# Hybrid decoder block on 8 cores: W_o casts in 16 pieces, W_o loads released by GLU steps, FFN loads gated

## The chip, the cores and the metric

The kernel runs on the 8 cores of one Trainium2 chip. Each core computes one of the 8 sequences of the batch, with its own copy of all weights in memory; the cores exchange nothing. The time is the device time in microseconds of the slowest core, as the median of several runs.

## What is computed

Per sequence: 2048 tokens, width 2048. The mixer has two halves of 1024 columns, attention and a state-space model (SSM); a SwiGLU feed-forward network (FFN) of width 5632 follows.

```python
xn = rms_norm(x, g_pre_mix)
q, k, v, u = split(xn @ w_in, [1024, 1280, 1536])          # 2048 x 2560
attn = sliding_window_attention(rotary(q), rotary(k), v, sinks)   # window 128, 16 query heads, 4 kv heads
y = s5_ssm(u, a_re, a_im, log_dt, b_re, b_im, c_re, c_im, d_skip)  # 64 groups of 16 channels, 64 complex states
z = gelu(y)
ssm = z * sigmoid(z @ w_glu + b_glu)                        # GLU, w_glu 1024 x 1024
mix = concat([rms_norm(attn), rms_norm(ssm)]) @ w_o         # 2048 x 2048
h = x + rms_norm(mix, g_post_mix)
hid = silu(rms_norm(h) @ w_gate) * (rms_norm(h) @ w_up)     # 2048 x 5632
out = h + rms_norm(hid @ w_down, g_post_ffn)
```

## The kernel before, in words

**Order of the work.** The kernel text does not run in its own order. Every operation is recorded in a list (`Prog.record`, `Prog.dma`) with a priority `P.prio`, and `Prog.schedule` lays the list out by a model of durations: for each of five engines (tensor, vector, scalar, gpsimd, sync) it takes, of the operations whose inputs are ready in the model, the one of lowest priority number. What comes out is one fixed order for each engine; on the chip each engine goes through its own order and waits, at each instruction, for the semaphores of what that instruction depends on. An instruction that waits holds all behind it on its engine. All instructions are emitted from one line (L430 before, L433 in the changed kernel), so rows of the profile are told apart by their tiles. Two queues carry the transfers: those with a cast from f32 to bf16, and other loads of weights, are issued on POOL (q="gpsimd"); plain copies and DMA transposes are issued on SP (q="sync").

**Stages.** (1) x is normalised and transposed to `xnT`; `proj_u` projects u in two halves of 16 steps (`ws`, eviction into `ust` on ACT), which go to DRAM (`uscr`). (2) 32 steps `ssm_pair(q)` run the SSM; every fourth begins with eight loads of 64 KB into `uring` and ends with eight stores of `zst` into `zscr`. A table for each step is computed on ACT and POOL (`ytmp`, `ktmp`), and `prep` makes the matrices. The projections of v, k and q fill TensorE between (`wh`, weights cast by POOL loads; rotary on DVE and POOL). (3) `zconv` loads z back (`zraw`) and applies GELU. (4) `glu` is 32 steps of 8 matmuls (512 columns each) with the weights `wglu[0]`, `wglu[1]`, ACT's tanh, and a DVE product into `M1`; the first `LOOK` = 6 of the 16 tiles of attention run beside it. (5) `oproj(tt)` multiplies one tile of 128 tokens by W_o, in PSUM banks 0 and 1, with the other ten tiles of attention between, in banks 2 to 7; it adds x, stores h (`hscr`), normalises (`hn`) and transposes into `hnT` on SP. (6) The FFN: `gate_up(0)`, `down(0)`, `gate_up(1)`, `down(1)`, each for half of the tokens. `unit` is one of 44 steps of a `gate_up`: a load of 1 MB (in bf16) into `raw`, five sums of 128x1024 on DVE into `wsm`, and seven `product`s of 8 matmuls of 512 columns.

**An attention tile** is, four times: scores on TensorE, maximum on DVE, exp on ACT into one of three `Pb`, two AFFINE_SELECT on POOL, a DMA transpose into `PT` on SP, and the product with v (`v1`, PT) on TensorE. At its end a normalised row block `anb` is made on POOL and transposed into `qT`, which `oproj` reads.

**The transfers that the change touches.** `cast_wo(k)` (k = 0..7) casts 256 rows of W_o from f32 into the DRAM scratch `woscr`; it waits for the eight `zscr` stores of block k. `load_wo(k)` loads them into `Wo[k]` (1 MB); it waits for the cast and for the memory of its slot only. `wglu[0]` and `wglu[1]` are cast on the way in. `unit` loads `raw` as soon as the slot is free; two slots are used in turn, and the first, third, fifth... unit of the first `gate_up` use raw.146, the others raw.147. `pbk` gives products the PSUM banks in turn, from bank 0. The loop at the end of `build_nc` puts the ten later attention tiles between the `oproj`s so that the last two `oproj`s have none ahead of them.

## Time and profile before

| | |
|---|---|
| time, median of 3 runs | 2639.48 us (2635.19 to 2640.18) |
| the profiled execution | 2639.14 us |
| its span on the slowest core (core 3) | 2637.6 us |
| spans of the 8 cores | 2611.4 to 2637.6 us |
| TensorE busy | 2446.0 us, 93% of the span |
| VectorE, ScalarE, GpSimd busy | 1521.8, 859.5, 616.8 us |
| mean granted TensorE clock, core 3 | 0.967 of full speed |

The profile is of one execution on the slowest core. Busy times are of the records of an engine; idle time stands with what ended it. The granted clock is the share of full speed that TensorE was given. In the rows "SPq" is the issue of a transfer on SP; "DMA a<-b" is the transfer itself.

### The profile page before, as it was taken

The numbers are of one execution on the slowest core, as the hardware profiler recorded it, in microseconds if no ns is written. First come the engines' busy times: TensorE is split into PE (matmuls) and PEld (weight loads), VectorE is DVE, ScalarE is ACT, GpSimd is POOL, SyncE is SP. The second block draws the span as 40 slices with busy tenths as digits, with TensorE's granted clock in tenths as the row PEclk, the third lists the DMA queues.
The fourth block names the chain that finished last, engine by engine and source line by source line (L and its number), as shares of the span: only waits on it lengthen the run. The fifth ranks groups of instructions, "written<-read, shape, count | busy, mean of one in ns | idle before, by whom it ended". The sixth has DMA issues, their size and how long they took to land.

```text
span 2637.6 us, 33838 instructions; the slowest of 8 cores (2611.4 to 2637.6 us)
## 1 busy us (share of the span) xinstructions
PE 2446.0 (93%) x12896; PEld 1202.8 (46%) x12896; DVE 1521.8 (58%) x2354; ACT 859.5 (33%) x1662; POOL 616.8 (23%) x696
## 2 busy tenths in 40 slices
PE   3798978957999789999999999999999999999998
PEld 2444747823444334444444444444444444444443
DVE  6746763738778668777777500006878877810003
ACT  7644433348566432232223100003222222200002
POOL 3235647734343201010101111100001010111112
PEclk9897979979999899999999999999999999999999
DMA  8477777465698898667676966549999967775457
GB/s 215 127 132 130 110 108 119 84 154 146 151 216 215 187 129 134 91 82 94 80 95 81 191 108 108 101 58 168 172 180 174 146 83 93 89 119 80 73 105 238
DMA packets 484573, 340.77 MB, mean 129 GB/s; under 512 B 181824, under 2 KB 448448, under 8 KB 475584
## 3 DMA queue, kind: packets, MB, share of 16 engines
q0 software_dynamic: 257424, 167.85, 47.4%
q1 hardware_dynamic: 226992, 170.77, 25.4%
q8 instruction: 106, 1.74, 0.3%
q14 instruction: 51, 0.42, 0.1%
HBM read 405.60 MB, written 62.91 MB: 178 GB/s over the span
## 4 chain that ended last, share of the span: by engine, by line
PE 77%; DMA 9%; DVE 6%; issue 3%; POOL 2%; ACT 2%; SPq 1%; POOLq 0%; DVEq 0%; ACTq 0%
PE ps L430 77%; DMA ws.6_48<-w_in 1%; DMA PT.125_167<-Pb.124_166 1%; DVE M1.2_44 L430 1%; SPq L430 1%; DMA raw.146_188<-w_gate 1%; DMA hnT.143_185<-hn.142_184 1%; DMA zraw.108_150<-zscr 1%; DMA raw.148_190<-w_up 1%; DMA uring.89_131<-uscr 1%; DVE hn.142_184 L430 0%; DMA raw.147_189<-w_up 0%; DMA kT.4_46<-qr.84_126 0%; DVE TT.50_92 L430 0%; DVE ast.26_68 L430 0%
## 5 line engine op out<-in xcount | busy, mean ns | idle before, releaser
L430 DVE TENSOR_TENSOR hf.234_276<-ps,gpo.189_231 128x512 f32<-128x512 f32 x16 | 11.1, 691 | 243.4 <-ACT junk.144_186 L430 233.6
L430 ACT ACTIVATE junk.144_186<-ps 128x512 bf16<-128x512 f32 x48 | 28.6, 596 | 293.5 <-PE ps L430 287.4
L430 PE MATMUL ps<-hnT.143_185,wsm.150_192 128*128 128x512 bf16 x528 | 121.1, 379 | 0.3 <-DVE wsm.150_192 L430 0.3
L430 PE MATMUL ps<-hnT.143_185,wsm.152_194 128*128 128x512 bf16 x528 | 121.1, 379 | 0.0
L430 PE MATMUL ps<-hnT.143_185,wsm.151_193 128*128 128x512 bf16 x528 | 121.1, 379 | 0.0
L430 PE MATMUL ps<-hnT.143_185,wsm.153_195 128*128 128x512 bf16 x528 | 121.1, 379 | 0.0
L430 ACT ACTIVATE ps<-ps 128x512 f32<-128x512 f32 x32 | 18.6, 582 | 296.2 <-DVE ev.175_217 L430 138.5
L430 DVE TENSOR_TENSOR wsm.153_195<-raw.149_191 128x1024 bf16<-128x1024 bf16 x110 | 68.5, 685 | 70.8 <-DMA raw.149_191<-w_gate 68.3
L430 DVE TENSOR_TENSOR wsm.152_194<-raw.148_190 128x1024 bf16<-128x1024 bf16 x110 | 69.9, 684 | 31.1 <-DMA raw.148_190<-w_up 31.1
L430 POOL DMA_DIRECT2D raw.148_190<-w_up x22 | 25.2, 1145 | 261.2 <-PE ps L430 125.6
L430 POOL DMA_DIRECT2D raw.146_188<-w_gate x22 | 25.2, 1144 | 252.8 <-PE ps L430 197.3
L430 POOL DMA_DIRECT2D raw.149_191<-w_gate x22 | 25.1, 1141 | 249.6 <-PE ps L430 107.8
L430 PEld LDWEIGHTS ps<-hnT.143_185,wsm.150_192 128*128 128x128 bf16 x528 | 51.6, 98 | 62.9 <-issue 1.0
L430 PEld LDWEIGHTS ps<-hnT.143_185,wsm.151_193 128*128 128x128 bf16 x528 | 51.7, 98 | 62.3
L430 PEld LDWEIGHTS ps<-hnT.143_185,wsm.152_194 128*128 128x128 bf16 x528 | 51.7, 98 | 62.3
L430 PEld LDWEIGHTS ps<-hnT.143_185,wsm.153_195 128*128 128x128 bf16 x528 | 51.7, 98 | 62.3
L430 POOL DMA_DIRECT2D raw.147_189<-w_up x22 | 25.3, 1149 | 230.7 <-DVE wsm.150_192 L430 120.4
L430 DVE TENSOR_TENSOR wsm.150_192<-raw.146_188 128x1024 bf16<-128x1024 bf16 x110 | 68.6, 685 | 18.0 <-DMA raw.146_188<-w_gate 17.8
L430 DVE TENSOR_TENSOR wsm.151_193<-raw.147_189 128x1024 bf16<-128x1024 bf16 x110 | 68.6, 684 | 4.3 <-DMA raw.147_189<-w_up 4.2
L430 PE MATMUL ps<-wh.9_51,xnT.1_43 128*128 128x256 bf16 x512 | 67.3, 291 | 0.6 <-ACT rr.79_121 L430 0.6
L430 DVE TENSOR_REDUCE ast.26_68<-ps 128x1 f32<-128x1024 f32 x32 | 39.0, 1219 | 46.9 <-PE ps L430 38.2
L430 PE MATMUL ps<-wh.10_52,xnT.1_43 128*128 128x256 bf16 x512 | 64.2, 283 | 0.0
(1348 smaller groups left out, 6271.3 us busy)
## 6 DMA issues: line engine op xcount, KB each, us to landing
raw.146_188<-w_gate POOLq DMA_DIRECT2D x22, 1024.0 KB, 9.5
raw.147_189<-w_up POOLq DMA_DIRECT2D x22, 1024.0 KB, 9.3
raw.149_191<-w_gate POOLq DMA_DIRECT2D x22, 1024.0 KB, 12.4
raw.148_190<-w_up POOLq DMA_DIRECT2D x22, 1024.0 KB, 12.7
woscr<-w_o POOLq DMA_DIRECT2D x8, 1024.0 KB, 11.9
xr.137_179<-x SPq DMA_DIRECT2D x8, 1024.0 KB, 6.7
xr.138_180<-x SPq DMA_DIRECT2D x8, 1024.0 KB, 6.7
hscr<-xr.137_179 SPq DMA_DIRECT2D x8, 1024.0 KB, 4.7
```

The source lines that it names most:

```text
L430: inst = getattr(eng, m)(*a, **kw)
```

## The change

The diff, whole but for what only repeats. In words: the W_o casts become 16 pieces of 128 rows. Pieces 0 to 7 (k = 0..3) wait for evictions 17, 19, ... 31 of the 32 of `proj_u`, pieces 8 to 15 for the last operation of `ssm_pair(1)`, `ssm_pair(5)`, ... `ssm_pair(29)`; none waits for `zscr` any more. The upper half of w_glu is cast into a DRAM scratch in four pieces behind `ssm_pair(4)`, (12), (20), (28), and `wglu[1]` is loaded from there as bf16. `load_wo(k)` waits for the tanh of GLU step 3k. `lat` adds to the landing time in the model alone. The third unit's load waits for the transpose of the last `hn` tile; the first two are modelled as landing 12 us later, so that what needs them is ordered later. Products start with bank 2. The ten later attention tiles are placed so that the last three `oproj`s have none ahead of them.

```diff
--- before.py
+++ after.py
@@ -249,7 +249,7 @@
                 op.aset = (0, 6)
         return op
 
-    def dma(self, out, in_, q="sync", rk=(), wk=(), cast=False, **kw):
+    def dma(self, out, in_, q="sync", rk=(), wk=(), after=(), lat=0.0, **kw):
         op = self.begin(q)
         op.dma = True
         kw = dict(kw, out=out, in_=in_)
@@ -257,6 +257,9 @@
         self.track(op, (), kw, "dma")
         self.touch(op, [("d", k) for k in rk], 0xFF, False)
         self.touch(op, [("d", k) for k in wk], 0xFF, True)
+        for d in after:
+            self._dep(op, d, True)
+        op.lat = lat
         nb = max(ap_bytes(out), ap_bytes(in_))
         tr = kw.get("transpose")
         op.dur = (1.2 if tr else 0.57) if q == "sync" else 1.1
@@ -333,13 +336,13 @@
                         sw_free += op.nb
                     else:
                         hw_free = b + op.nb
-                    op.fin = hw_free + 1.4
+                    op.fin = hw_free + 1.4 + op.lat
                 else:
                     b = max(sw_free, s + op.dur)
                     sw_free = b + op.nb
                     if hw_free > b:
                         sw_free += 0.5 * min(hw_free - b, op.nb)
-                    op.fin = sw_free + 1.9
+                    op.fin = sw_free + 1.9 + op.lat
             else:
                 op.fin = s + op.dur + (0.06 if e == "tensor" else 0.03)
             left -= 1
@@ -767,6 +770,8 @@
             pj[0] += 1
             return bk
 
+        usteps = []
+
         def proj_u(h):
             sl = ws[h % 2]
             for tb in range(4):
@@ -776,8 +781,8 @@
                         for c in range(16):
                             T.matmul(ps[:, bk, :], lhsT=sl[:, c, blk * 128:(blk + 1) * 128],
                                      rhs=xnT[:, c, tb * 512:(tb + 1) * 512], start=(c == 0), stop=(c == 15))
-                    A.activation(out=ust[:, blk, :, tb * 64:(tb + 1) * 64],
-                                 in_=ps[:, bk, :].rearrange("p (c j) -> p j c", j=8), func=AF.Copy)
+                    usteps.append(A.activation(out=ust[:, blk, :, tb * 64:(tb + 1) * 64],
+                                               in_=ps[:, bk, :].rearrange("p (c j) -> p j c", j=8), func=AF.Copy))
             for blk in range(4):
                 c0 = (4 * h + blk) * 128
                 P.dma(uscr[:, c0:c0 + 128, :].rearrange("j p c -> p j c"), ust[:, blk, :, :], wk=[("u", 4 * h + blk)])
@@ -941,6 +946,8 @@
                     A.activation(out=zT[h][:, b, :].rearrange("p (c j) -> p c j", j=8),
                                  in_=ps[:, bk:bk + 2, :].rearrange("p a (j c) -> p c (a j)", c=128), func=AF.Gelu_apprx_tanh)
 
+        gsteps = []
+
         def glu():
             n = 0
             for tb in range(4):
@@ -955,7 +962,7 @@
                         for c in range(8):
                             T.matmul(ps[:, bk, :], lhsT=wglu[c // 4][:, c % 4, e8 * 128:(e8 + 1) * 128], rhs=zt[:, c, zs],
                                      start=(c == 0), stop=(c == 7))
-                    A.activation(out=sg, in_=ps[:, bk, :], func=AF.Tanh, scale=0.5, bias=hb[:, e8:e8 + 1])
+                    gsteps.append(A.activation(out=sg, in_=ps[:, bk, :], func=AF.Tanh, scale=0.5, bias=hb[:, e8:e8 + 1]))
                     V.scalar_tensor_tensor(out=M1[:, e8, ts_], in0=sg, scalar=1.0, in1=zt[:, e8, zs], op0=ALU.add,
                                            op1=ALU.mult)
                     if e8 % 4 == 0:
@@ -1034,13 +1041,15 @@
         hnT = sb("hnT", 32 * KB, [128, 16, 2048], BF16)
         w_o_v = w_o.rearrange("(c p) n -> p c n", p=128)
 
+        glscr = dscr("glscr", [128, 4, 1024], BF16)
+        w_glu_v = w_glu.rearrange("(c p) n -> p c n", p=128)
         woscr = dscr("woscr", [8, 128, 2, 2048], BF16)
 
-        def cast_wo(k):
-            P.dma(woscr[k], w_o_v[:, 2 * k:2 * k + 2, :], q="gpsimd", rk=[("z", k, j) for j in range(8)], wk=[("wo", k)])
+        def cast_wo(k, i, op):
+            P.dma(woscr[k, :, i, :], w_o_v[:, 2 * k + i, :], q="gpsimd", after=(op,), wk=[("wo", k, i)])
 
         def load_wo(k):
-            P.dma(Wo[k][:, :, :], woscr[k], q="gpsimd", rk=[("wo", k)])
+            P.dma(Wo[k][:, :, :], woscr[k], q="gpsimd", rk=[("wo", k, i) for i in range(2)], after=(gsteps[3 * k],), lat=6.0)
 
         junk = [sb("junk", CO + 4096 + 1024 * i, [128, 512], BF16) for i in range(2)]
 
@@ -1068,7 +1077,7 @@
             A.activation(out=hn[:, :], in_=xr[:, :], func=AF.Square, scale=1.0 / math.sqrt(D), accum_out=m2)
             rstd(r2, m2)
             V.scalar_tensor_tensor(out=hn[:, :], in0=xr[:, :], scalar=r2, in1=gpf[:, :], op0=ALU.mult, op1=ALU.mult)
-            P.dma(hnT[:, :, tsl], hn[:, :], transpose=True)
+            P.dma(hnT[:, :, tsl], hn[:, :], transpose=True, wk=[("hn", tt)])
 
 
         HT = 32 * KB
@@ -1125,7 +1134,7 @@
             half(b12, b12, b22, ALU.subtract)
             half(n3, b11, b22, ALU.add)
 
-        pbk = [0]
+        pbk = [2]
 
         def product(lhs, rhs):
             bk = pbk[0] % 8
@@ -1138,7 +1147,8 @@
         def unit(blk, u, w_v, s):
             par = (u + blk) % 2
             r, m = raw[blk][par], wsm[blk][par]
-            P.dma(r[:, :, :], w_v[:, :, s * 256:(s + 1) * 256], q="gpsimd", wk=[("gu", blk, u)])
+            P.dma(r[:, :, :], w_v[:, :, s * 256:(s + 1) * 256], q="gpsimd", wk=[("gu", blk, u)],
+                  rk=[("hn", 15)] if blk == 0 and u == 2 else (), lat=12.0 if blk == 0 and u < 2 else 0.0)
             a11, a21 = r[:, 0:8, 0:128], r[:, 0:8, 128:256]
             a12, a22 = r[:, 8:16, 0:128], r[:, 8:16, 128:256]
             V.tensor_tensor(out=m[:, 0, :, :], in0=a11, in1=a22, op=ALU.add)
@@ -1274,9 +1284,15 @@
         for q in range(32):
             P.prio = 10.0 + q
             ssm_pair(q)
+            P.prio = 60.0 + q
+            if q % 4 == 1:
+                cast_wo(4 + q // 8, q // 4 % 2, P.ops[-1])
             if q % 4 == 3:
-                P.prio = 60.0 + q
-                cast_wo(q // 4)
+                P.prio = 20.0
+                cast_wo(q // 8, q // 4 % 2, usteps[16 + q // 2])
+            if q % 8 == 4:
+                i = q // 8
+                P.dma(glscr[:, i, :], w_glu_v[:, 4 + i, :], q="gpsimd", after=(P.ops[-1],), wk=[("gl", i)])
             if q % 4 == 3 and q < 20:
                 P.prio = q - 4.0
                 prep(q // 4 + 3)
@@ -1309,8 +1325,8 @@
                 proj_t("q", wq[a], 4 + 2 * a, tt, (0, 1, 4)[(2 * tt + a) % 3], 2 * tt + a)
         P.prio = 255.0
         wgv = w_glu.rearrange("(c p) n -> p c n", p=128)
-        for i in (0, 1):
-            P.dma(wglu[i][:, :, :], wgv[:, 4 * i:4 * i + 4, :], q="gpsimd")
+        P.dma(wglu[0][:, :, :], wgv[:, 0:4, :], q="gpsimd")
+        P.dma(wglu[1][:, :, :], glscr, q="gpsimd", rk=[("gl", i) for i in range(4)])
         P.prio = 238.0
         P.dma(gat[:, :], gvecs[4:5, 0:1024].partition_broadcast(128))
         P.exp0 = True
@@ -1327,7 +1343,7 @@
         P.dma(gpf[:, :], gvecs[2:3, :].partition_broadcast(128))
         for tt in range(NT):
             P.prio = 510.0 + 10 * tt - ADV
-            for at in range(min(NT, LOOK + (NT - LOOK) * tt // (NT - 2)), min(NT, LOOK + (NT - LOOK) * (tt + 1) // (NT - 2))):
+            for at in range(min(NT, LOOK + (NT - LOOK) * tt // (NT - 3)), min(NT, LOOK + (NT - LOOK) * (tt + 1) // (NT - 3))):
                 attention(at)
             P.prio = 515.0 + 10 * tt
             oproj(tt)
```

**POOL, where the GLU begins.** `Pb` belongs to an attention tile (AFFINE_SELECT), `anb` is a tile's result, `sqb` a square of the GLU. Before:

```order
L430 DMA wglu.113_155<-w_glu 128x4x1024
L430 DMA Wo.129_171<-woscr 128x4096
L430 DMA Wo.130_172<-woscr 128x4096
L430 AFFINE_SELECT Pb.124_166<-Pb.124_166 128x4x128 x2
L430 DMA Wo.131_173<-woscr 128x4096
L430 TENSOR_TENSOR anb.128_170<-attn.127_169,gat.13_55 128x1024
L430 AFFINE_SELECT Pb.122_164<-Pb.122_164 128x4x128 x2
L430 DMA Wo.132_174<-woscr 128x4096
L430 AFFINE_SELECT Pb.123_165<-Pb.123_165 128x4x128 x2
L430 DMA Wo.133_175<-woscr 128x4096
L430 DMA Wo.134_176<-woscr 128x4096
L430 TENSOR_TENSOR sqb.118_160<-M1.2_44 128x512
```

In the changed kernel:

```order
L433 DMA wglu.113_155<-glscr 128x4096
L433 AFFINE_SELECT Pb.124_166<-Pb.124_166 128x4x128 x2
L433 TENSOR_TENSOR anb.128_170<-attn.127_169,gat.13_55 128x1024
L433 AFFINE_SELECT Pb.122_164<-Pb.122_164 128x4x128 x2
L433 DMA Wo.129_171<-woscr 128x4096
L433 TENSOR_TENSOR sqb.118_160<-M1.2_44 128x512
L433 AFFINE_SELECT Pb.123_165<-Pb.123_165 128x4x128 x2
L433 DMA Wo.130_172<-woscr 128x4096
L433 AFFINE_SELECT Pb.124_166<-Pb.124_166 128x4x128 x2
L433 TENSOR_TENSOR sqb.118_160<-M1.2_44 128x512
L433 DMA Wo.131_173<-woscr 128x4096
L433 AFFINE_SELECT Pb.122_164<-Pb.122_164 128x4x128 x2
```

The first six W_o loads stood in a row with four attention operations between them and ahead of the first `sqb`; now each stands behind operations of the GLU or attention, with its wait for a GLU step.

**POOL, at the first steps of the SSM.** `ytmp` and `ktmp` are the tables of `ssm_pair`, `wh` the weights of v and k. Before:

```order
L430 TENSOR_TENSOR ytmp.95_137<-ytmp.95_137,ktmp.97_139 128x256
L430 DMA wh.8_50<-w_in 128x16x256
L430 DMA wh.9_51<-w_in 128x16x256
L430 TENSOR_SCALAR ktmp.96_138<-ytmp.94_136 128x256
L430 TENSOR_TENSOR ytmp.94_136<-ytmp.94_136,ktmp.96_138 128x256
L430 TENSOR_SCALAR ktmp.97_139<-ytmp.95_137 128x256
```

In the changed kernel:

```order
L433 TENSOR_TENSOR ytmp.95_137<-ytmp.95_137,ktmp.97_139 128x256
L433 DMA woscr<-w_o 128x2048
L433 DMA wh.8_50<-w_in 128x16x256
L433 DMA wh.9_51<-w_in 128x16x256
L433 TENSOR_SCALAR ktmp.96_138<-ytmp.94_136 128x256
L433 DMA woscr<-w_o 128x2048
L433 TENSOR_TENSOR ytmp.94_136<-ytmp.94_136,ktmp.96_138 128x256
L433 DMA woscr<-w_o 128x2048
L433 TENSOR_SCALAR ktmp.97_139<-ytmp.95_137 128x256
L433 DMA woscr<-w_o 128x2048
L433 TENSOR_TENSOR ytmp.95_137<-ytmp.95_137,ktmp.97_139 128x256
```

Four pieces of the W_o cast stand among the first table operations, where none stood.

**DVE, where the first FFN load is needed.** `wsm` are sums of the loaded weights, `ast` and `attn` belong to attention, `Ab`, `xr`, `hn` and `stat` to `oproj`. Before:

```order
L430 RECIPROCAL ast.26_68<-ast.26_68 128x8
L430 TENSOR_TENSOR attn.127_169<-ps,ast.26_68 128x512
L430 TENSOR_TENSOR wsm.150_192<-raw.146_188 128x1024 x3
L430 SCALAR_TENSOR_TENSOR hn.142_184<-xr.137_179,stat.20_62,gpf.141_183 128x2048
L430 TENSOR_REDUCE ast.27_69<-ps 128x1
L430 TENSOR_TENSOR Ab.139_181<-ps,gpm.140_182 128x512
L430 TENSOR_SCALAR ast.27_69<-ast.27_69,ngs.21_63 128x1
L430 TENSOR_TENSOR Ab.139_181<-ps,gpm.140_182 128x512
L430 TENSOR_TENSOR ast.27_69<-sm.15_57,ast.27_69 128x8
```

In the changed kernel:

```order
L433 TENSOR_TENSOR ast.27_69<-sm.15_57,ast.27_69 128x8
L433 TENSOR_TENSOR attn.127_169<-ps,ast.27_69 128x512
L433 TENSOR_TENSOR Ab.139_181<-ps,gpm.140_182 128x512 x2
L433 TENSOR_TENSOR wsm.150_192<-raw.146_188 128x1024
L433 TENSOR_TENSOR Ab.139_181<-ps,gpm.140_182 128x512
L433 TENSOR_REDUCE stat.20_62<-stat.20_62 128x1
L433 TENSOR_TENSOR wsm.150_192<-raw.146_188 128x1024 x2
L433 SCALAR_TENSOR_TENSOR xr.137_179<-Ab.139_181,stat.20_62,xr.137_179 128x2048
L433 TENSOR_TENSOR ast.27_69<-ps,ast.27_69 128x8
L433 TENSOR_TENSOR Ab.139_181<-ps,gpm.140_182 128x512
```

Three sums stood ahead of a maximum (TENSOR_REDUCE) of an attention tile and of two `Ab`; now one and then two sums stand behind that maximum and between later `oproj` operations.

## Rows read from the trace of the kernel before

**Rows 1.** The page's first line.

```profile
span 2637.6 us, 33838 instructions; the slowest of 8 cores (2611.4 to 2637.6 us)
```

**Rows 2.** Windows: us, busy us (count) of each engine, granted clock, DMA share, GB/s.

```profile
130.00:230.00 100.00, 97.64 (x554) 48.03 (x552) 58.65 (x102) 49.34 (x114) 42.26 (x42) 0.97 0.70 124
...
320.00:370.00 50.00, 37.13 (x225) 21.82 (x224) 36.08 (x64) 20.55 (x56) 25.29 (x38) 0.73 0.65 108
...
528.00:558.00 30.00, 2.44 (x17) 1.21 (x18) 6.10 (x13) 7.40 (x10) 10.80 (x17) 0.54 0.96 270
...
558.00:643.00 85.00, 76.86 (x458) 35.63 (x459) 60.76 (x102) 69.64 (x103) 37.89 (x38) 0.98 0.41 82
...
858.00:985.00 127.00, 100.02 (x479) 43.61 (x479) 80.91 (x108) 47.78 (x99) 21.84 (x20) 0.91 0.87 158
```

**Rows 3.** Timeline of PE: start, us, engine, operation, count, idle before and releaser.

```profile
557.98 0.60 PE L430 MATMUL ps<-v1.5_47,PT.125_167 128*128 128x65 bf16 x8 [21.78 <-DMA PT.125_167<-Pb.124_166]
...
558.39 1.90 PE L430 MATMUL ps<-zT.110_152,wglu.112_154 128*128 128x512 bf16 x4
...
603.11 0.40 PE L430 MATMUL ps<-v1.5_47,PT.125_167 128*128 128x65 bf16 x8 [0.94 <-DMA PT.125_167<-Pb.123_165]
```

**Rows 4.** Timeline of POOL, W_o and w_glu loads.

```profile
528.88 0.81 POOL L430 DMA_DIRECT2D wglu.113_155<-w_glu  x1
...
548.19 0.53 POOL L430 DMA_DIRECT2D Wo.134_176<-woscr  x1 [7.54 <-DMA qT.3_45<-qr2.87_129]
```

**Rows 5.** Timeline of SP (issues), transposes of attention.

```profile
532.51 10.95 SPq L430 DMA_TRANSPOSE PT.125_167<-Pb.124_166  x1
...
596.22 1.22 SPq L430 DMA_TRANSPOSE PT.125_167<-Pb.123_165  x1
```

**Rows 6.** DMA issues: tile, queue, count, KB each, median us from issue to landing.

```profile
raw.146_188<-w_gate POOLq DMA_DIRECT2D x22, 1024.0 KB, 9.5
...
woscr<-w_o POOLq DMA_DIRECT2D x8, 1024.0 KB, 11.9
...
zscr<-zst.107_149 SPq DMA_DIRECT2D x64, 64.0 KB, 2.5
...
Wo.136_178<-woscr POOLq DMA_DIRECT2D x1, 1024.0 KB, 5.5
...
hnT.143_185<-hn.142_184 SPq DMA_TRANSPOSE x16, 3.8
```

**Rows 7.** Timeline of POOL, casts of W_o in the SSM.

```profile
341.77 0.69 POOL L430 DMA_DIRECT2D woscr<-w_o  x1 [1.44 <-DMA zscr<-zst.107_149]
...
405.31 0.66 POOL L430 DMA_DIRECT2D woscr<-w_o  x1 [3.55 <-DMA zscr<-zst.107_149]
```

**Rows 8.** Timeline of PE in the SSM.

```profile
356.81 0.64 PE L430 MATMUL ps<-uring.89_131,A1T.67_109 128*64 128x256 bf16 x4 [7.44 <-DMA uring.89_131<-uscr]
...
416.35 1.86 PE L430 MATMUL ps<-zraw.108_150,identb.16_58 128*128 128x256 bf16 x8 [5.76 <-DMA zraw.108_150<-zscr]
```

**Rows 9.** Timeline of DVE before the FFN.

```profile
887.97 1.90 DVE L430 TENSOR_TENSOR wsm.150_192<-raw.146_188 128x1024 bf16<-128x1024 bf16 x3 [7.70 <-DMA raw.146_188<-w_gate]
```

**Rows 10.** Timeline of PE, last `oproj`s and first units.

```profile
888.80 0.60 PE L430 MATMUL ps<-v1.5_47,PT.126_168 128*128 128x65 bf16 x8 [4.88 <-DMA PT.126_168<-Pb.123_165]
...
894.01 1.01 PE L430 MATMUL ps<-Wo.129_171,qT.3_45 128*128 128x512 bf16 x2 [4.61 <-DVE ast.27_69 L430]
...
924.86 0.59 PE L430 MATMUL ps<-Wo.129_171,qT.3_45 128*128 128x512 bf16 x2 [3.14 <-DMA qT.3_45<-anb.128_170]
...
965.30 3.57 PE L430 MATMUL ps<-xe.154_196,raw.146_188 128*128 128x512 bf16 x8 [5.06 <-DMA raw.146_188<-w_gate]
...
978.02 3.29 PE L430 MATMUL ps<-xe.155_197,wsm.150_192 128*128 128x512 bf16 x8 [2.91 <-DVE wsm.150_192 L430]
```

**Rows 11.** Timelines of SP and POOL at the last `hn`.

```profile
951.30 9.14 SPq L430 DMA_TRANSPOSE hnT.143_185<-hn.142_184  x1
...
948.57 1.14 POOL L430 DMA_DIRECT2D raw.146_188<-w_gate  x1 [22.22 <-PE ps L430]
```

## The prediction

> **What bounds the kernel now.** I read the page's first line first [rows 1]: 2637.6 us of span. The profiled execution took 2639.1 us, 1.5 us of it outside the span and 0.3 us under the median of 2639.48, so the sum below is made against 2639.1 and holds for the median too. TensorE is busy for 93% of the span, and from the second half of the mixer on it has nothing to wait for: inside the FFN no edit of this change can be worth anything. So I asked for windows of each stage [rows 2], and then, in the stages where TensorE is not full, for what ended its waits. Four places have it. In 528 to 558 it is busy for 2.4 of 30 us. In the GLU (558 to 643) it lacks 8 of 85. In 320 to 370 it lacks 13 of 50, and has a granted clock of 0.73. From 858 to 985, the way into the FFN, it lacks 27 of 127. TensorE's idle time in these places is the only thing that the change can remove, and the clock lost behind it.
>
> The waits themselves show transfers that hold up small ones. At 557.98 a product with v starts after 21.78 us of waiting for a transpose [rows 3]. That transpose kept SP for 10.95 us at 532.51, while one at 596.22 kept it for 1.22 [rows 5]. Ahead of the slow one POOL had issued the second w_glu load at 528.88, and then six loads of W_o up to 548.19 [rows 4]; the DMA share in that stretch is 0.96 and 270 GB/s move [rows 2].
>
> **Part A, W_o loads released by GLU steps, w_glu's upper half as bf16.** Now POOL holds only the w_glu load there. A load of 1 MB of bf16 lands in 5.5 us when nothing else is in flight, Wo.136 in [rows 6]. Issued at 528.88 with 0.81 us of issue it is there at 535.2, and in TensorE's new order the first GLU step stands ahead of the product with v that waited. In the old order that step starts at 558.39 [rows 3]. That is 23.2 us sooner; about 1 us of attention work (0.60 us for the product, as much for one group of scores) moves behind it, so 22.2 us.
>
> The eight W_o loads don't vanish, and six of them now fall into the GLU. What one does there is seen once: at 596.22 a transpose is issued with a load of W_o beside it, and the product that needs it starts at 603.11, 6.9 us later, after 0.94 us of waiting [rows 3, 5]. 6 x 0.94 = 5.6 us are given back. Bounds: nothing given back, if each load falls where TensorE has other work (-22), and 3.1 us for each (6.9 less the 3.8 that a transpose takes as a median [rows 6]), 18.6 us (-4). I take 5.6, since it is the one measured in this very stage. **A: -17.**
>
> Why should spacing help at all? The row says that the transpose issue is nine times as long with six loads queued as with one. The Trainium skill, "DMA: Bandwidth & Descriptors", section "Queues, rings and completion order", says that each DMA engine takes turns between the queues that have work, packet by packet. By that rule the depth of the other queue would not matter, only that it has work, and spacing would bring only what lies outside the loads; the trace disagrees in size (10.95 us against 1.22), and I go by the trace. What the rule would make of the time is the first rival.
>
> **Part B, W_o casts in 16 pieces, earlier.** Before, a cast waits for the `zscr` stores of its block, so it is issued just where the next block's `uring` loads are in flight. At 341.77 it is issued, and at 356.81 TensorE has waited 7.44 us for `uring`; at 405.31 another, and at 416.35 it has waited 5.76 us for `zraw` [rows 7, 8]. A cast lands in 11.9 us [rows 6]. Ten of the 16 pieces now stand in POOL's order ahead of the time when the second was issued before, in 130 to 230, where TensorE is busy for 97.6 of 100 us while the DMA share is 0.70 [rows 2]. The six others are of half the size and wait for steps 9, 13, ... 29 of the SSM, not for the `zscr` stores at a block's end. I count the 7.44 us as gone, and half of the 5.76 (a last piece is still near): -10.3. A clock of 0.73 over 50 us is half speed for 27 of them; TensorE lacks 13 us there, so some 14 us of matmuls ran at half speed and took 7 us too long. About half of that follows the 7.44 us wait: -3. Against it, 20 transfers stand where 8 stood. In 130 to 230 only 2.4 us of TensorE are idle, and the pieces can add there; I put +2, and +2 for the others. **B: -9**, between -20 (all of both waits and of the clock) and +6 (no wait gone, 0.5 us for each of 12 more transfers).
>
> POOL has to issue 12 more transfers at about 0.7 us [rows 7], 8 us over 300 in which it is busy for about half of the time. That costs nothing, but they are gates: a piece that waits holds the table operation behind it. That is the last rival.
>
> **Part C, the way into the FFN.** Here three edits act together. First, DVE: at 887.97 it had waited 7.70 us for the first `raw` load, with a maximum of an attention tile and `oproj` operations queued behind [rows 9]. TensorE waited 4.88 us for a transpose that the same load slowed and then 4.61 us for that DVE operation, at 888.80 and 894.01 [rows 10]. In the new order DVE's sums stand behind that maximum and more `oproj` work. The 4.61 us go; of the 4.88, which are the transfer's, I take half, because the last attention tiles have one more `oproj` behind them to fill TensorE: -7. Second, that shift also ends attention one `oproj` earlier, so the wait of 3.14 us for the last `anb` transpose at 924.86 [rows 10] goes: -3.1. The group at 894.01 took 1.01 us where such a pair takes 0.59 at full speed, and the clock is low for the next few too: -1.
>
> Third, the gate on the third unit's load. Before, that load was issued at 948.57 and slowed the last `hn` transpose, issued at 951.30, to 9.14 us on SP [rows 11]; the matmuls that need the load started at 965.30 and others, behind DVE, at 978.02, both with long durations (3.57 and 3.29 us a group against 1.9: half the clock) [rows 10]. Now the transpose lands first: 951.3 + 3.8, then 1.1 us of issue and 9.5 us for the load [rows 6, 11], which is 965.7. The load is no earlier than before. But two more of the 14 products of the first two units now stand ahead of the last `oproj`, so TensorE gets to the gap 3.5 us sooner and waits longer; what is won is that DVE is free when the load lands, so that the 2.91 us behind it go, with some of the half clock. I put -1 for the whole. **C: -12**, between -20 (all five waits of [rows 10]) and +5 (nothing gone, and TensorE's gap at the third load 5 us longer).
>
> First products in banks 2 and up: it takes away a dependence on `oproj`'s evictions, for which no wait is in the trace. Nothing, hidden under the `oproj`s between which they stand. `lat` itself issues nothing.
>
> **Sum.** 2639.1 - 17 - 9 - 12 = 2601.1: **2601 us**.
>
> **Rivals.**
> *1. A load in flight slows each transpose, however shallow the queue.* In the GLU 8 MB then lie over most of the stage, and each of the six moved loads costs TensorE 3.1 us instead of 0.94: +13, 2614 us. For it: 6.9 us with a single load. Against it: the SP issue of 1.22 us with it. This is what the rule of taking turns (Part A) would do. Chance 0.17.
> *2. The FFN's way in gains nothing:* the first load still meets the last attention transposes, and the gated load's gap takes back the rest. 2613 us. For it: the load's landing time above is no earlier. Against it: a DVE wait of 7.70 us that the order alone caused. Chance 0.12.
> *3. Smaller transfers cost more in sum.* 64 KB lands in 2.5 us, 1 MB in 5.5 [rows 6], so some 2.3 us of each do not depend on size. 12 more transfers are 27.6 us of transfer time in the SSM; all on the path, in place of the 4 us counted in B: 2625 us. Against it: they lie where TensorE has projections to do. Chance 0.05. The Trainium skill, "DMA: Bandwidth & Descriptors", section "Anatomy of one DMA", speaks against this change in the same way, with a fixed cost of about 2.0 us a transfer; an estimate from it is 24 us in place of 27.6. The rows here agree with its size.
> *4. The gates hold POOL: slower.* 28 transfers on POOL now wait for a step of another engine (16 pieces, 4 of w_glu, 8 of W_o), and behind each stands a table operation or an AFFINE_SELECT of a chain that TensorE waits for in a fixed order. Gates of this kind cost POOL 1.44 and 3.55 us before [rows 7]; at their mean of 2.5 us, each reaching TensorE, 70 us: 2671 us. From 1.4 us a gate the gain is gone. For it: nothing but the order says that the steps come when the model has them. Against it: the order puts a piece where its step is done in the model, and TensorE is in front of POOL there by its projections. Chance 0.06.
> That the change does not do what it says (gates that are met long before, so the loads stay in one bunch) is no case of its own: POOL's new order puts GLU and attention operations between the loads whatever the gates do.
>
> **Numbers.** Forecast 0.60, rivals 0.17, 0.12, 0.05, 0.06. The range is 2580 to 2630: below, nearly all of what A, B and C could give beyond their values (5, 11 and 8, together 24); above, rivals 1 to 3, 1 and 2 together among them. Out of it lie rival 4 and the tails. 0.2% is 5 us, about what a measurement of this kernel can tell from no change. Faster 0.90; the same 0.04, rivals 1 to 3 in one; slower 0.06, rival 4.
>
> **What would show it.** A: the wait of 21.78 us gone, the first GLU step at about 535 on a clock that starts as before, eight W_o loads 5 to 10 us apart, and TensorE in the GLU with 5 to 6 us more of waits for PT. B: no wait above 3 us for `uring` or `zraw`, and a granted clock above 0.9 in 320 to 370. C: no wait of DVE for `raw` above 3 us, and one wait of TensorE of 5 to 10 us for the third unit's load. It would be wrong if waits for PT in the GLU came to 20 us, if POOL stood idle at `woscr` with `ytmp` behind it, or if the wait at the third unit were above 15 us.

## The result, and the profile after

The changed kernel takes 2625.30 us (median of 6 runs), the kernel before in the same session 2638.13 us. One of the six, at 2978.87 us with a granted clock of 0.85 to 0.87 on every core, is a slow one and is left out of the ratio. The ratio is 0.9948, with a 95% interval of 0.9933 to 0.9963: 13.7 us faster (9.8 to 17.7, each as its share of 2638.13). Forecast were 2601 us, 38 us faster. The time lies in the range, near its upper end; the sign is right and the size is not.

The page of the changed kernel, first line, against [rows 1]:

```profile
span 2618.5 us, 33812 instructions; the slowest of 8 cores (2595.2 to 2618.5 us)
```

Windows of the changed kernel on core 3, as all rows below unless another core is named, over the places of [rows 2] (us, busy us and count of each engine, granted clock, DMA share, GB/s), the third of them the GLU from its first step on:

```profile
130.00:230.00 100.00, 93.61 (x493) 42.98 (x494) 47.27 (x83) 41.56 (x98) 39.45 (x44) 0.94 0.96 140
...
320.00:370.00 50.00, 42.06 (x326) 28.50 (x325) 38.75 (x71) 23.99 (x64) 36.21 (x51) 0.90 0.66 101
...
544.00:618.00 74.00, 67.70 (x395) 31.12 (x396) 51.08 (x84) 52.38 (x82) 36.72 (x41) 0.97 0.67 167
858.00:985.00 127.00, 116.23 (x551) 51.53 (x550) 92.44 (x124) 49.31 (x105) 15.97 (x14) 0.95 0.81 161
```

Each stretch that was thin has filled up: 320 to 370 has 42.06 us of TensorE where it had 37.13, and 858 to 985 has 116.23 where it had 100.02. But 130 to 230, which had 97.64, has fallen to 93.61, with the DMA share up from 0.70 to 0.96. Fixed windows mislead once a kernel's stages move, so I cut the spans at landmarks instead: the first and last matmul of a kind on each core (the GLU's start is its first matmul with `wglu.113`, which comes 1.7 us into the first step). In microseconds, as the mean of the 8 cores of one profiled execution (matmul work at full speed is worked out from the columns in TensorE's order, 2.4 columns a nanosecond):

| stage | before | after | work at full speed, before / after |
|---|---|---|---|
| start to last u product | 227.8 | 234.2 | 144.2 / 144.2 |
| to the first attention score | 231.8 | 231.6 | 164.6 / 164.6 |
| to the first GLU step | 99.0 | 71.4 | 60.4 / 59.8 |
| GLU, first to last step | 82.2 | 80.4 | 67.9 / 67.2 |
| to the last `oproj` | 294.3 | 303.7 | 249.1 / 253.8 |
| to the end of the first `gate_up` | 537.3 | 534.2 | 522.2 / 518.8 |
| the rest | 1152.9 | 1152.3 | 1126.4 / 1126.4 |
| span | 2625.3 | 2607.8 | |

One stage gives 27.6 us: TensorE's waits in it fall from 31.1 to 6.8 us, and its granted clock rises from 0.84 to 0.96 (all means of the cores). The `oproj` stage takes 9.4 back, of which 4.7 is work that moved into it; its waits are 1.5 us fewer, and the other 6.2 us are neither waits nor work at full speed. The SSM shows +6.2 up to the first score, with 7.9 us more of waits (98.0 to 105.9).

**Part A's place.** Timeline of PE of the changed kernel at the start of the GLU (start, us, operation, count, idle before and its releaser), against [rows 3]:

```profile
537.80 0.41 PE L433 MATMUL ps<-v1.5_47,PT.126_168 128*128 128x65 bf16 x8 [0.78 <-DMA PT.126_168<-Pb.123_165]
540.38 0.59 PE L433 MATMUL ps<-kT.4_46,qT.3_45 64*128 64x256 bf16 x4 [2.17 <-ACT Pb.124_166 L433]
544.30 1.87 PE L433 MATMUL ps<-zT.110_152,wglu.112_154 128*128 128x512 bf16 x4 [3.33 <-DMA wglu.113_155<-glscr]
```

The same timeline of SP, against the 10.95 us of [rows 5]:

```profile
541.56 1.72 SPq L433 DMA_TRANSPOSE PT.125_167<-Pb.124_166  x1
```

The wait of 21.78 us has gone; what is left ahead of the first GLU step is 0.78 us for a transpose, 2.17 for ACT and 3.33 for the w_glu load. That load was issued at 538.21, took 0.60 us of issue, and the step starts 5.5 us behind that, as the prediction had it. PE's waits of the changed kernel in 544 to 618 (what it waited for: us in total, times, longest) show that the W_o loads, issued between 548.9 and 607.0 and 2.7 to 13.6 us apart, took little back (the waits for PT in the GLU are 2.4 us as the mean of the cores, 1.8 before):

```profile
PE ps L433 <- DMA wglu.113_155<-glscr: 3.3, 1, 3.3
PE ps L433 <- DMA PT.126_168<-Pb.122_164: 1.8, 1, 1.8
PE ps L433 <- ACT sgb.117_159 L433: 1.5, 1, 1.5
```

**Part B's place.** The changed kernel around 220 us, by SP, DVE and PE:

```profile
218.77 6.54 SPq L433 DMA_TRANSPOSE A1T.68_110<-A1.44_86  x1
225.36 18.12 SPq L433 DMA_DIRECT2D uscr<-ust.75_117  x2
```

```profile
241.03 0.69 DVE L433 TENSOR_TENSOR A1.44_86<-TT.49_91,TT.50_92 128x512 bf16<-128x512 f32 x1 [16.43 <-DMA A1T.68_110<-A1.44_86]
```

```profile
246.30 0.37 PE L433 MATMUL ps<-pab.98_140,identb.16_58 128*128 128x256 bf16 x1 [13.65 <-DVE Rb.102_144 L433]
...
266.64 1.06 PE L433 MATMUL ps<-uring.89_131,A1T.66_108 128*64 128x256 bf16 x8 [8.21 <-DMA uring.89_131<-uscr]
```

POOL issued four W_o pieces and one w_glu piece between 208.47 and 223.22. DVE then waited 16.43 us for a transpose, and TensorE 13.65 us for DVE. The old wait of 7.44 us for `uring` [rows 8] has a successor of 8.21 us, 90 us earlier. The 5.76 us for `zraw` has become 2.30. Core 3 is the worst of the eight here: the longest wait for `Rb` is 3.8 to 6.9 us on three cores and 9.7 to 13.6 on five. As the mean of the cores, up to the first score, the waits for `uring` and `zraw` fall from 15.4 to 9.2 us, while those for DVE's `Rb` and `zst` grow from 11.5 to 29.2.

**Part C's place.** PE and POOL of the changed kernel before the FFN, against [rows 10, 11]:

```profile
936.91 1.89 PE L433 MATMUL ps<-hnT.143_185,raw.146_188 128*128 128x512 bf16 x8 [1.76 <-DVE hnT.143_185 L433]
...
956.05 3.57 PE L433 MATMUL ps<-xe.154_196,raw.146_188 128*128 128x512 bf16 x8 [4.48 <-DMA raw.146_188<-w_gate]
```

```profile
945.45 1.14 POOL L433 DMA_DIRECT2D raw.146_188<-w_gate  x1 [39.76 <-DMA hnT.143_185<-hn.142_184]
```

This is close to what was forecast for its own place: no wait of DVE for `raw` above 3 us, and one of TensorE for the third unit's load, of 4.48 us where 5 to 10 had been written. The loss came earlier, in the `oproj` stage.

### The profile page after: what moved, and what is told of

Same layout as the page of the kernel before. It is cut to its first block, busy times and chain, and to the rows that moved or that the text cites. A ratio compares the mean times of both kernels' runs of the same rounds, so it can differ in the third digit from the quotient of the medians.

```text
span 2618.5 us, 33812 instructions; the slowest of 8 cores (2595.2 to 2618.5 us)
## 1 busy us (share of the span) xinstructions
PE 2445.9 (93%) x12896; PEld 1203.6 (46%) x12896; DVE 1524.8 (58%) x2354; ACT 848.9 (32%) x1654; POOL 618.6 (24%) x708
## 4 chain that ended last, share of the span: by engine, by line
PE 81%; DMA 7%; DVE 6%; issue 2%; POOL 2%; ACT 1%; SPq 1%; POOLq 0%; DVEq 0%; ACTq 0%
PE ps L433 81%; DMA ws.6_48<-w_in 1%; DVE M1.2_44 L433 1%; DMA A1T.68_110<-A1.44_86 1%; SPq L433 1%; DMA raw.148_190<-w_up 1%; DMA PT.126_168<-Pb.123_165 1%; DMA uring.89_131<-uscr 0%; DVE ast.27_69 L433 0%; DMA A1T.66_108<-A1.44_86 0%; DVE hn.142_184 L433 0%; DMA raw.146_188<-w_gate 0%; DVE TT.49_91 L433 0%; DVE TT.50_92 L433 0%; DVE Rb.102_144 L433 0%
## 5 line engine op out<-in xcount | busy, mean ns | idle before, releaser
L433 POOL DMA_DIRECT2D raw.146_188<-w_gate x22 | 25.2, 1144 | 266.3 <-PE ps L433 182.8
L433 POOL DMA_DIRECT2D raw.148_190<-w_up x22 | 25.2, 1145 | 255.9 <-PE ps L433 117.4
L433 PE MATMUL ps<-wh.9_51,xnT.1_43 128*128 128x256 bf16 x512 | 65.8, 286 | 0.3 <-ACT rr.79_121 L433 0.2
L433 DVE TENSOR_TENSOR Ab.139_181<-ps,gpm.140_182 128x512 f32<-128x512 f32 x64 | 43.5, 684 | 38.4 <-ACT junk.145_187 L433 22.3
L433 PE MATMUL ps<-xnT.1_43,ws.6_48 128*128 128x512 bf16 x256 | 61.9, 402 | 1.9 <-DVE xnT.1_43 L433 1.0
## 6 DMA issues: line engine op xcount, KB each, us to landing
raw.149_191<-w_gate POOLq DMA_DIRECT2D x22, 1024.0 KB, 11.2
```

Source lines behind the costliest of these rows:

```text
L433: inst = getattr(eng, m)(*a, **kw)
```

## The experiments

**How they are read.** A part is worth a few us, and the slowest of eight cores scatters more than that. In the kernel of part C alone, TensorE's order is that of before as far as the first `oproj`s, and yet its profiled execution reached the first attention score 9.5 us later (469.1 against 459.6, mean of cores). Its windows of core 0 and core 3, two out of 100 to 220 us each, tell why. Core 0:

```profile
100.00:120.00 20.00, 18.05 (x128) 9.88 (x126) 12.04 (x11) 15.30 (x25) 0.00 (x0) 1.00 0.39 145
...
180.00:200.00 20.00, 20.00 (x126) 9.82 (x125) 16.60 (x24) 7.72 (x19) 14.45 (x12) 1.00 0.29 66
```

Core 3, the same kernel, the same execution:

```profile
100.00:120.00 20.00, 19.12 (x110) 9.72 (x109) 12.47 (x12) 13.70 (x22) 0.00 (x0) 0.81 0.40 129
...
180.00:200.00 20.00, 19.13 (x89) 8.13 (x88) 14.78 (x29) 6.85 (x18) 3.58 (x4) 0.81 0.38 51
```

Core 3 is granted 0.81 where core 0 has full speed, and its last u product ends at 250.5 us against 225.9. 0.81 is neither of the two levels, 1.2 and 2.4 GHz, and it stands in both rows of core 3. So next to the ratio of the slowest cores I use a second measure: the mean span of all cores whose mean granted clock was 0.9675 or more, over all runs that the ratio compares, with its standard error from run to run. The kernel before gives 2622.4, 2622.6, 2622.7 and 2622.7 in the four calls, and the changed kernel 2609.2 in its own: -13.4. (The kernel before has no such figure for that call; the plain kernels below, too, are compared across calls, on the strength of these four equal means.) The limit of 0.9675 is a choice. In the kernel before the granted clocks fall into two groups, up to 0.964 and from 0.966 on, and the limit cuts a few cores off the upper one. With a limit of 0.9655 the differences in the two tables move by 2 us at most, but that of plain_gates_spread by 4.4. The expectations below were written with rougher means; the tables are by this one.

**One part at a time, transposes in place.** a_alone has the gates and the w_glu scratch beside the eight old casts, b_alone the 16 pieces only, c_alone all of part C:

```diff
+            P.dma(Wo[k][:, :, :], woscr[k], ..., after=(gsteps[3 * k],), lat=6.0)     # a_alone, a_c
+            P.dma(glscr[:, i, :], w_glu_v[:, 4 + i, :], ..., wk=[("gl", i)])          # a_alone, a_c
+            P.dma(woscr[k, :, i, :], w_o_v[:, 2 * k + i, :], ..., after=(op,), ...)   # b_alone
+                  rk=[("hn", 15)] ..., lat=12.0 ...   and NT - 3, pbk = [2]          # c_alone, a_c
```

> The kernel before with part A alone: W_o loads released by GLU steps, w_glu's upper half from a bf16 scratch (its four casts in the SSM stand beside the eight old W_o casts). As predicted, with loads that slow the GLU's transposes: -17 us. Theory 1 (after the result: the stage from the first attention score to the first GLU step became 27.6 us shorter as the mean of the cores and the GLU 1.8 us shorter, so nothing is given back): -25 us or more. Rival (the parts only share a reshuffled order, and the whole -13 us of the change is what A is worth): -13 us.

> The kernel before with part B alone: W_o casts in 16 pieces at their new places, W_o loads and w_glu loads as before. As predicted: -9 us. Theory 1 (a bunch of early pieces in flight at 208 to 243 us stops the SSM's chain, which the stage up to the first attention score shows as 6.2 us longer): slower by 4 to 8 us, and a PE wait for Rb of some 10 us near 240. Rival (the four w_glu casts or A's and C's new order did that): 0 or faster.

> The kernel before with part C alone: order as if the first two raw loads landed 12 us later, third unit's load behind the last hn transpose, attention's tiles one oproj earlier, first products from bank 2. As predicted: -12 us. Theory 1 (the stages from the first oproj to the end of the first gate and up block are 6 us longer in sum): slower by 0 to 6 us. Rival (the loss there comes from A, whose loads and attention tiles move into the stage, and C is worth what was forecast): -8 to -12 us.

> Parts A and C without B: the eight old W_o casts, with w_glu's four casts beside them. As predicted: -17 and -12, so -29 us. Theory 1 (A -25, C 0 to +6, B +6 in the full change): -19 to -25 us, thus 6 to 10 us faster than the full change's -13. Rival (B is harmless, and the time is lost in C): -13 us, as the full change.

| kernel | ratio of the slowest cores, 95% | mean span, against 2622.4 |
|---|---|---|
| a_alone | 0.9960 (0.9932 to 0.9988) | 2612.5 ± 2.2: -10 |
| b_alone | 0.9974 (0.9951 to 0.9996) | 2624.8 ± 0.5: +2 |
| c_alone | 0.9996 (0.9967 to 1.0025) | 2626.4 ± 1.5: +4 |
| a_c | 0.9945 (0.9911 to 0.9978) | 2609.5 ± 1.6: -13 |

Part A carries most of the change, and with C all of it. My first theory after the result was half wrong too: the stage to the first GLU step falls to 71.1 us and the GLU to 79.1, together -31, but A is worth -10. Its `oproj` stage takes 304.7 us instead of 294.3, with only 1.3 us more work. For B the two measures disagree in sign (-0.3% and +0.1%); it is small, and the +4 to +8 is refuted. Nor is the wait for `Rb` of some 10 us near 240 there: between 200 and 300 us the longest on any core is 6.5. C's -12 shows neither alone nor on top of A.

The stretch from the first score to the end of the first `gate_up` is free of the early low clock, and so a third measure, of one execution each: 1012.8 us before, 992.2 in a_alone, 1010.6 in b_alone, 1011.7 in c_alone, 987.8 in a_c and 989.7 in the changed kernel (mean of the cores).

Where a_alone waits in the `oproj` stage, by PE's waits from 618 to 935:

```profile
PE ps L433 <- DVE ast.27_69 L433: 9.0, 3, 4.7
PE ps L433 <- ACT rbc.14_56 L433: 4.6, 1, 4.6
PE ps L433 <- DVE attn.127_169 L433: 4.2, 3, 1.5
PE ps L433 <- ACT Pb.122_164 L433: 3.6, 2, 2.8
```

and its DVE timeline just behind the GLU:

```profile
625.81 7.68 DVE L433 SCALAR_TENSOR_TENSOR M1.2_44<-M1.2_44,sm.15_57,rbc.14_56 128x512 bf16<-128x512 bf16 x6
633.42 0.68 DVE L433 TENSOR_TENSOR attn.127_169<-ps,ast.27_69 128x512 f32<-128x512 f32 x1
634.02 1.40 DVE L433 SCALAR_TENSOR_TENSOR M1.2_44<-M1.2_44,sm.15_57,rbc.14_56 128x512 bf16<-128x512 bf16 x2
635.34 1.21 DVE L433 TENSOR_REDUCE ast.26_68<-ps 128x1 f32<-128x1024 f32 x1
```

In this order DVE scales `M1` in a run of six, then two, with an attention maximum behind them. But the kernel before has such runs too, longer ones, also with a maximum behind:

```profile
646.57 6.13 DVE L430 SCALAR_TENSOR_TENSOR M1.2_44<-M1.2_44,sm.15_57,rbc.14_56 128x512 bf16<-128x512 bf16 x8
654.12 5.97 DVE L430 SCALAR_TENSOR_TENSOR M1.2_44<-M1.2_44,sm.15_57,rbc.14_56 128x512 bf16<-128x512 bf16 x8 [1.42 <-ACT rbc.14_56 L430]
660.01 1.21 DVE L430 TENSOR_REDUCE ast.26_68<-ps 128x1 f32<-128x1024 f32 x1
```

There TensorE waits 4.50 us for `Ab` at 661.97; here it waits 4.55 us for ACT's `rbc` at 636.29 and 4.03 for `ast` at 644.93. As the mean of the cores, TensorE's waits on DVE for `ast` in this stage go from 5.6 us to 10.5 and on ACT for `Pb` and `rbc` from 1.4 to 9.1, while those for `Ab` fall from 7.7 to 0.7 and for PT from 11.5 to 6.8. All waits of the stage together go from 30.2 to 33.8. So of the 10.4 us, 3.6 are waits and 1.3 work; 4.1 are lost to a granted clock of 0.943 in place of 0.954, and 1.4 have no place. Which half of A brings it, the next series tells.

**Plain copies in place of transposes.** All further kernels have, in `Prog.dma`, behind the planning:

```diff
+        if tr:
+            del kw["transpose"]
+            kw["in_"] = in_.rearrange("p (c j) -> p c j", j=128)
```

These kernels leave the transposition out, so what follows it computes on untransposed data, and their output is not the block's; only their times are used. The order on every engine stays the same. The series asks whether transposing is part of the mechanism, and gives the field on which the parts were taken further apart. The single parts below were not tried with transposes.

> The kernel before with each of its 168 transposing transfers turned into a plain copy of the same bytes between the same tiles, in the same order on every queue. It leaves the transposition out, so what is behind it computes on untransposed data; the work of every engine keeps its shape. Theory 1 (what holds up the first attention transfers is any small transfer's fate behind seven bulk loads): the first product with v still waits over 12 us, and the time is within 1% of the kernel before. Rival (only a transposing transfer is held up so long, as it needs its queue's issue to wait for the transfers ahead): that wait falls below 6 us, and the kernel is 20 us or more faster.

> The changed kernel with the same replacement (the transposition is left out). Theory 1: 10 to 18 us faster than the kernel before with plain copies, as with transposes. Rival: no faster than the kernel before with plain copies, within 4 us, since no transfer is left that bulk loads could hold up; a slower one would show what the pieces, gates and the order cost without their gain.

PE of plain_before at the place of [rows 3], and the SP issue that was held there:

```profile
543.15 0.60 PE L433 MATMUL ps<-v1.5_47,PT.125_167 128*128 128x65 bf16 x8 [13.39 <-DMA PT.125_167<-Pb.124_166]
```

```profile
531.24 8.21 SPq L433 DMA_DIRECT2D PT.126_168<-Pb.122_164  x1
```

The wait is 13.39 us instead of 21.78, and on the eight cores 11.2 to 14.8 instead of 20.3 to 22.8: small transfers behind the bunch are held, transposing ones longer. The copy that TensorE waits for was issued at 525.78 in 0.49 us and was long in landing; it is the next one that SP takes 8.21 us to issue, where with transposes the very one waited for took 10.95. The ratios to the kernel before are 0.9939 (0.9900 to 0.9978) and 0.9884 (0.9829 to 0.9939); the mean spans 2604.7 ± 0.6 and 2596.3 ± 2.1. The change is worth -8 here (± 2.2), a little under the 10 of theory 1 and twice the 4 of its rival, and its stages move as with transposes. So I use the field for comparisons, with part A's stage worth less in it (88.4 to 70.8 us); that a part is worth the same with transposes is not shown.

**Part A taken apart, and the whole without the scratch.**

> The kernel before with plain copies (the transposition is left out) and half of part A: W_o loads released by GLU steps, both halves of w_glu in float32 as before, no casts of it in the SSM; TensorE's order is that of before. The plain kernel before has 15.1 us of waits for transfers of attention's probabilities before the first GLU step, as the mean of the cores. Theory 1 (the gates make the gain): those waits fall below 7 us, the GLU and the oproj stage do not grow, and the mean of the cores' spans is 8 us or more under the plain kernel before. Rival (the scratch and the order it brings make the gain): the waits stay above 12 us, and the mean is within 3 us.

> The kernel before with plain copies (the transposition is left out) and the other half of part A: w_glu's upper half from a bf16 scratch with four casts in the SSM, the W_o loads in one bunch as before; the first GLU step stands ahead of the product with v. Theory 1 (the gates make the gain): the wait only moves behind the first GLU step, and the mean of the spans is 0 to 6 us above the plain kernel before. Rival (the order makes it): 8 us or more under it.

> The full change with plain copies (the transposition is left out) and without the bf16 scratch, so without its four casts in the SSM. The full change with plain copies had a mean span 11.7 us under the plain kernel before, and its oproj stage was 13.9 us longer. Theory 1 (the scratch's order moves attention work behind the GLU, where TensorE waits 10.9 us for VectorE instead of 4.0, and its casts cost 5 us in the SSM): the oproj stage is 6 us or more shorter than in the full change, and the mean span 5 us or more under it. Rival (the scratch earns what it costs): mean span within 3 us of the full change, or above it.

> Plain copies (the transposition is left out), the gates of part A and part C, with the eight old casts: neither the 16 pieces nor the scratch. Theory 1 (only the gates gain, B is worth nothing, C 0 to 4 us): the mean span 12 to 20 us under the plain kernel before, at or below the full change's -11.7. Rival (the pieces are worth the 9 us that were forecast): 5 us or more above plain_full_no_scratch.

**The pieces and part C taken apart.** plain_gates_nt3 adds only `NT - 3` to the gates, plain_gates_lat only `lat=12.0` and `pbk = [2]`, plain_gates_b the 16 pieces as in the change. plain_gates_spread has them so:

```diff
-            if q % 4 == 1:
-                cast_wo(4 + q // 8, q // 4 % 2, P.ops[-1])
-            if q % 4 == 3:
-                P.prio = 20.0
-                cast_wo(q // 8, q // 4 % 2, usteps[16 + q // 2])
+            if q % 2 == 1:
+                P.prio = 60.0 + q
+                cast_wo(q // 4, q // 2 % 2, P.ops[-1])
```

> Plain copies (the transposition is left out), the gates of part A and part B's 16 pieces; neither scratch nor part C. Cores with a granted clock of 0.9675 or more: the gates alone had a mean span of 2592.9 us, and the pieces were worth -4.0 on top of gates and C. Theory 1 (the three parts add): 2587 to 2591, the fastest of all. Rival (the pieces gained only because C was there, alone they were +3.1): 2594 to 2598.

> As plain_gates_b, but all 16 pieces one by one behind every second step of the SSM, the eight early ones (released by u steps, in flight together between 205 and 230 us) no longer ahead. Theory 1 (pieces that pile up ahead of the first SSM blocks cost what they gain later): 3 to 6 us under plain_gates_b. Rival (early is what makes the room, and each piece that stands among uring and zraw loads costs): 3 us or more above it.

> Plain copies (the transposition is left out), the gates of part A, and of part C only the attention tiles one oproj earlier. Gates alone: 2592.9 us in the same measure; with all of C 2599.1. Theory 1 (the earlier tiles bring the waits of 4.1 us for ACT's probabilities and 2.3 us more for DVE's attn, and are what C costs): 2596 to 2600. Rival (the order of DVE's sums and the held load are what C costs): 2590 to 2594.

> Plain copies (the transposition is left out), the gates of part A, and of part C only the planner's 12 us for the first two raw loads, with first products from bank 2: no tiles earlier, no gate on the third load. Theory 1 (the earlier tiles are what C costs, this order is worth what was forecast for it): 2587 to 2592, under the gates alone at 2592.9. Rival (this order lets two of the FFN's first products stand idle behind DVE): 2596 to 2600.

All with plain copies; the mean span stands against the 2604.7 of plain_before:

| kernel | ratio to the kernel before, 95% | mean span |
|---|---|---|
| plain_scratch | 0.9983 (0.9947 to 1.0019) | 2610.6 ± 1.3: +6 |
| plain_gates | 0.9872 (0.9808 to 0.9936) | 2593.1 ± 2.3: -12 |
| plain_gates_nt3 | 0.9884 (0.9830 to 0.9937) | 2598.7 ± 1.8: -6 |
| plain_gates_lat | 0.9869 (0.9824 to 0.9914) | 2595.3 ± 1.4: -9 |
| plain_gates_c | 0.9882 (0.9818 to 0.9945) | 2599.0 ± 0.8: -6 |
| plain_full_no_scratch | 0.9869 (0.9820 to 0.9918) | 2595.1 ± 0.8: -10 |
| plain_after (full change) | 0.9884 (0.9829 to 0.9939) | 2596.3 ± 2.1: -8 |
| plain_gates_b | 0.9835 (0.9788 to 0.9881) | 2589.0 ± 1.5: -16 |
| plain_gates_spread | 0.9840 (0.9792 to 0.9888) | 2582.1 ± 1.9: -23 |

The eight gates alone do as much as all of the change. Their waits for PT ahead of the GLU fall from 15.1 to 6.2 us, and neither the GLU (81.9 us against 83.1) nor the `oproj` stage (288.0 against 286.1) grows by more than 2 us. PE's waits of plain_gates from 455 to 536:

```profile
PE ps L436 <- DMA PT.125_167<-Pb.122_164: 4.4, 1, 4.4
PE ps L436 <- DMA PT.125_167<-Pb.124_166: 3.4, 1, 3.4
```

The scratch alone makes the kernel slower, and it is the scratch that brings the longer `oproj` stage: in plain_scratch the first GLU step starts 71.3 us after the first score (88.4 before), but the GLU grows from 83.1 to 91.3 us, as the bunch only meets the next transfers (waits for PT 10.2 us), the `oproj` stage from 286.1 to 302.0, and the SSM up to the first score from 228.2 to 232.7. TensorE's waits for `Rb` in that SSM stretch are 7.3 us in plain_before and in plain_gates, and 13.2 with the scratch. The scratch's casts also change the order of the work on TensorE, DVE and ACT there, so whether the casts or the order bring these waits is not shown. Without it the full change's `oproj` stage is 4.5 us shorter (295.5 against 300.0, theory 1 had said 6 or more), but the mean span does not show a gain: 2595.1 against 2596.3. In these mean spans the rival is borne out; whether the first GLU step 6 us earlier pays for the rest is left open.

Part C costs 5.9 us on top of the gates (± 2.4). Of its halves the earlier tiles cost 5.6 ± 2.9, and the order of DVE's sums 2.2 ± 2.7, which may be nothing; the theory that the latter earns is not borne out. From the first score to the end of the first `gate_up`, in one execution each, C costs 2.8 us, the tiles alone 4.4, and the sums alone earn 0.3 (988.5 us with the gates alone). The gate on the third unit's load was tried only within C. PE's waits from 620 to 1000, plain_gates_nt3:

```profile
PE ps L436 <- DVE Ab.139_181 L436: 13.9, 4, 7.3
PE ps L436 <- ACT Pb.123_165 L436: 4.1, 2, 2.9
```

plain_gates_lat:

```profile
PE ps L436 <- DVE Ab.139_181 L436: 7.0, 5, 3.3
PE ps L436 <- DMA raw.146_188<-w_gate: 7.0, 1, 7.0
PE ps L436 <- DVE ast.27_69 L436: 5.1, 1, 5.1
```

against plain_gates:

```profile
PE ps L436 <- DVE Ab.139_181 L436: 9.5, 6, 3.3
PE ps L436 <- DVE wsm.150_192 L436: 4.3, 4, 2.9
...
PE ps L436 <- DMA raw.146_188<-w_gate: 2.6, 1, 2.6
```

With the tiles pulled forward, TensorE is ahead of ACT's exp (4.1 us; of the plain kernels without the scratch, those with `NT - 3` have it and no other), and at 856 us, where the tiles have run out, an `oproj` waits 7.3 us for DVE's `Ab`. With the sums later, the 4.3 us for `wsm` go and 4.4 us more for the third unit's load come.

The pieces as in the change give -4.1 ± 2.7 on top of the gates; spread over the SSM they give -11.0 ± 3.0, so by this measure 6.9 ± 2.4 of what they could bring goes where they stand early. With the limit at 0.9655 it is 4.3, and over all cores 2.9. SP of plain_gates_b:

```profile
224.13 12.26 SPq L436 DMA_DIRECT2D uscr<-ust.75_117  x3
```

and of plain_gates_spread:

```profile
217.01 9.21 SPq L436 DMA_DIRECT2D uscr<-ust.75_117  x3
```

TensorE's waits from the last u product to the first score fall from 27.8 us (gates) to 25.2 and 22.9; for `uring` from 4.5 to 3.7 and 1.8. Counted from the start they are 90.0, 91.5 and 85.5. The six cores of each execution without the early 0.81 reach the first score at 451.9, 453.6 and 444.3 us. So the traces bear the difference out, as one execution each; the orders of TensorE, DVE and ACT in the SSM differ as well, so transfers and order are not told apart. The ratios of the slowest cores (0.9835, 0.9840) do not tell the two apart. In the same way plain_gates_spread is 14 us under the full change by mean span (2596.3), and 0.9840 against 0.9884 by ratios whose intervals overlap. The order of before with the gates and spread pieces, and transposes in place, was not tried.

## Why the prediction was right and wrong

- **A, the wait: right.** "22.2 us" for the first GLU step: its stage became 27.6 us shorter, as the mean of the cores. 24.3 us of it are waits, the rest goes with the clock, for which the sum had nothing. The step started at 544.30 on core 3 and not at 535, since that core came 12 us later out of the SSM. The 5.6 us "given back" in the GLU did not come (it became 1.8 us shorter, with 0.6 us more of waits for PT), and the first rival, 3.1 us for each load, is refuted with it. The rule of taking turns between queues (the Trainium skill, "DMA: Bandwidth & Descriptors", section "Queues, rings and completion order") would, as I read it, have made each load cost the same however spaced, and the traces disagree: with the loads spaced, the transposes of the GLU took 1.22 to 3.87 us on SP, most of them 1.22; a bunch of loads had held one for 10.95. My "with six loads queued" was misread: at 532.51 three W_o loads and the w_glu load had been issued (529.70, 530.23, 532.14, and 528.88), two more came while the transpose was held, and the sixth, at 548.19, behind it.
- **A, the rest: the step that failed first.** I counted "about 1 us of attention work" as all that the new order moves, and gave the `oproj` stage no cost. It grew by 10.4 us: 3.6 of waits, 1.3 of work, 4.1 of lower clock. The sum for A, -17, measured -10 by the mean span (by the ratio 3 to 18 us faster, which does not exclude it). With plain copies it is not the gates that do this (+2 us in that stage) but the scratch (+16), which I had taken as one thing with them.
- **B: the term mis-sized is what the pieces add, "+2, and +2 for the others".** The waits for transfers fell much as forecast: up to the first score those for `uring` and `zraw` are 15.4 us before and 7.2 in b_alone, -8.2 where I had -10.3. But those for DVE's `Rb` and `zst` grew from 11.5 to 19.1, +7.6 where I had +4, so all waits there fell by only 2.6 us (98.0 to 95.4), and the clock's -3 does not show. In the changed kernel, with a w_glu piece among them, the same DVE waits are 29.2. 2.4 us of idle time in 130 to 230 said how little TensorE had waited, not how much room the queues had. B measured +2 ± 1 alone, and -4 ± 3 on top of the gates: nothing that can be told from zero, in place of -9. Whether DVE waits so for its transposes or for the new order around the pieces stays open. The smaller `zraw` wait (5.76 to 2.30) and the clock in 320 to 370 (0.73 to 0.90) came as forecast, and were paid for earlier.
- **C: the step that failed is "that shift also ends attention one `oproj` earlier", taken to cost nothing.** With it the wait of 3.14 us was to go. It did, and so did the 7.70 us of DVE. But I asked only what ends, not what the tiles meet where they are put: ACT's exp (4.1 us) and DVE's `attn` (1.3 to 3.3 us, mean of cores) between the `oproj`s, and, with the tiles alone, `Ab` behind the last (7.3 us). C measured +4 ± 2 alone and +6 ± 2 on the gates, -3 ± 3 on top of all of A; from the first score to the end of the first `gate_up` the same three are -1.1, +2.8 and -4.4. -12 is in none of them. The second rival had the right direction.
- **Gates holding POOL:** refuted as a cause of slower, though the sign that I had written for it, POOL idle at `woscr`, came true. POOL stood idle for 32.0 us over four pieces that waited for `ust` (9.45, 13.27 us the longest), well above the 2.5 us that I had put. Yet TensorE lacked only 6.4 us in all of 130 to 230, where it had lacked 2.4, so most of that idle time reached nobody.
- **Left open.** The parts do not add: -10, +2 and +4 are not the -13 of the whole, and a_c, with -13, is already there. With standard errors of 1 to 2 us each, and orders that a planner lays out anew for each kernel, I can't split the rest. The trace of a_alone shows more than its 10 us, -20.6 from the first score to the last `oproj`, because it is of one of its fastest executions: the cores of that one that the measure counts have a mean span of 2603.6 us, the nine executions that it counts 2602.3 to 2624.6. What the slower ones lost, no trace shows. Its SSM is 5.4 us longer only by cores 4 and 5, granted 0.80 in 130 to 230; the other six reach the first score at 459.3 us, against 459.6 before.
